# Shuffles of one contiguous run per partition, with the halo kept in the gated values

**Profiler page.** The page is one execution under the profiler, slowest core; times in us unless marked ns, Lnnn a source line. Parts: engine busy times, 40 slices in busy tenths (PEclk is TensorE's granted clock), DMA queues, the critical chain, the costliest instruction groups (busy, mean ns, idle before and its releaser), DMA issues.

```text
span 1801.2 us, 30290 instructions; the slowest of 8 cores (1765.6 to 1801.2 us)
## 1 busy us (share of the span) xinstructions
PE 1627.1 (90%) x8528; PEld 780.7 (43%) x8528; DVE 1192.3 (66%) x2341; ACT 833.1 (46%) x1695; POOL 538.7 (30%) x784
## 2 busy tenths in 40 slices
PE   3789889698769669999899999999999999999997
PEld 1345435354423224444344444444444444444433
DVE  4465556474753537777797877878778787786763
ACT  3342444154332546666555445454454544544431
POOL 5655515554200000000143333333223333333320
PEclk9778799899889879999999999999999999999999
DMA  7567888647764786566654454555555545453412
GB/s 173 109 138 132 191 165 154 177 147 152 183 163 158 166 189 181 179 175 177 238 161 175 127 189 151 160 186 153 183 158 158 184 151 192 158 150 125 139 71 85
DMA packets 172486, 288.30 MB, mean 160 GB/s; under 512 B 111904, under 2 KB 114080, under 8 KB 171040
## 3 DMA queue, kind: packets, MB, share of 16 engines
q1 hardware_dynamic: 162624, 236.41, 43.0%
q0 software_dynamic: 4512, 31.07, 11.9%
q10 hardware_dynamic: 5184, 18.88, 3.5%
HBM read 241.86 MB, written 61.87 MB: 169 GB/s over the span
## 4 chain that ended last, share of the span: by engine, by line
PE 71%; DMA 12%; DVE 5%; SPq 5%; issue 4%; ACT 2%; DVEq 0%; ACTq 0%; POOLq 0%; POOL 0%
PE pmb L269 69%; DMA t<-t 5%; DMA x<-t 5%; SPq L1118 5%; DMA t<-x 3%; DVE t L804 1%; PE pmb L317 1%; ACT t L516 1%; PE ptb L388 1%; DVE t L761 0%; PE ptb L277 0%; DVE t L766 0%; DVE t L807 0%; ACT t L471 0%; ACT t L482 0%
## 5 line engine op out<-in xcount | busy, mean ns | idle before, releaser
L269 PE MATMUL pmb<-t,t 128*128 128x512 bf16 x6816 | 1525.2, 386 | 108.2 <-DMA t<-t 70.5
L269 PEld LDWEIGHTS pmb<-t,t 128*128 128x128 bf16 x6816 | 672.2, 99 | 932.3 <-issue 199.1
L1023 POOL TENSOR_TENSOR t<-t 128x512 bf16<-128x512 f32 x176 | 231.2, 1313 | 400.7 <-ACT t L554 347.8
L804 DVE SCALAR_TENSOR_TENSOR t<-pmb,t,t 128x511 f32<-128x511 f32 x352 | 261.9, 744 | 105.3 <-POOL t L1015 81.3
L548 ACT ACTIVATE t<-pmb,t 128x512 f32<-128x512 f32 x352 | 274.8, 785 | 77.2 <-PE pmb L269 77.1
L807 DVE SCALAR_TENSOR_TENSOR t<-pmb,t,t 128x510 f32<-128x510 f32 x352 | 263.3, 748 | 38.5 <-DVE t L804 2.3
L766 DVE TENSOR_TENSOR t<-pmb,t 128x512 f32<-128x512 f32 x192 | 130.7, 687 | 155.7 <-PE pmb L269 155.6
L471 ACT ACTIVATE t<-t 128x1024 bf16<-128x1024 f32 x132 | 139.3, 1055 | 188.5 <-DVE t L766 161.3
L1015 POOL TENSOR_TENSOR t<-t,t 128x2 f32<-128x2 f32 x264 | 68.6, 260 | 440.0 <-ACT t L548 372.5
L554 ACT ACTIVATE t<-t 128x512 f32<-128x512 f32 x176 | 110.6, 628 | 73.4 <-DVE t L807 73.2
L547 ACT COPY t<-pmb 128x2 f32<-128x2 f32 x264 | 41.4, 157 | 170.4 <-PE pmb L269 170.1
(11 more groups left out here) (84 smaller groups left out, 908.5 us busy)
## 6 DMA issues: line engine op xcount, KB each, us to landing
t<-wub SPq DMA_DIRECT2D x176, 512.0 KB, 3.8
t<-x SPq DMA_DIRECT2D x128, 512.0 KB, 5.4
x<-t SPq DMA_DIRECT2D x64, 512.0 KB, 3.5
t<-x ACTq DMA_DIRECT2D x32, 512.0 KB, 10.8
out<-t SPq DMA_DIRECT2D x32, 512.0 KB, 5.0
wub<-w_up POOLq DMA_DIRECT2D x4, 2816.0 KB, 31.7
t<-t SPq DMA_DIRECT2D x256, 32.0 KB, 3.8
t<-w_down POOLq DMA_DIRECT2D x1, 5632.0 KB, 42.1
```

The lines of the kernel that those rows point to most:

```text
L269: ins = e.matmul(out, lhsT=l, rhs=r, start=(i == 0), stop=(i == n - 1))
L804: e.scalar_tensor_tensor(out=a[:, 1:512], in0=bk[:, 0:511], scalar=vcol(V_FW + ch * 3 + 1), in1=a[:, 1:512], op0=ALU.mult, op1=ALU.add).th ...
L1023: e.tensor_tensor(out=actT[b % 2][:, j, :], in0=aGV[n % NA][:, 0, :], in1=aGV[n % NA][:, 1, :], op=ALU.mult).then_inc(*fgt.ev((b, j)))
```

**Timings so far.**

- time, median of 3 runs: 1795.95 us (1792.12 to 1797.11)
- the profiled execution's own time: 1802.73 us
- its span, slowest core (core 1): 1801.2 us
- spans of the eight cores: 1765.6 to 1801.2 us
- PE busy: 1627.1 us (90%)
- DVE, ACT, POOL busy: 1192.3, 833.1, 538.7 us
- DMA packets: 172486, of which under 512 B 111904
- transfers t<-t on SyncE's queue: 256 of 32.0 KB, 3.8 us to landing

**Reference program.**

```python
def conformer_conv_mixer(u, dw_w, dw_b, ln_g, ln_b):      # u: columns of h @ w_in
    val, gate = jnp.split(u, 2, axis=-1)                  # 512 channels each
    h = val * jax.nn.sigmoid(gate)
    h = causal_depthwise_conv(h, dw_w, dw_b)              # width 31
    h = layernorm(h, ln_g, ln_b)
    return jax.nn.silu(h)

# one layer; the sequence has 2048 tokens, the model 1024 channels
y_conv = conformer_conv_mixer(u_conv, ...)
y_pool = pooling_mixer(u_pool, pool_w, pool_scale)
x = x + jnp.concatenate([y_conv, y_pool], axis=-1) @ w_out
x = x + memory_cross_attention(rmsnorm(x), mem_n, w_q, w_kv, w_o)
x = x + conv_ffn(rmsnorm(x), w_up, dw_w, dw_b, w_down)
return rmsnorm(x, norm_final_g)
```

**Modification.** A block's gated values are stored as `glT[partition, p, c, 136]`, with each run of 128 positions behind the 8 halo columns of the convolution, where before the halo stood in `Z` alone. VectorE fills the halo (zeros at a sequence's start, else the last 8 columns of the block before) ahead of the block's first gating; GpSimd's halo into `Z` is gone, with the wait on it in `shuffle_z` and in the convolution. Each transfer of `shuffle_z` then moves one run of 4 x 136 values (1088 bytes) per partition in place of four of 256 bytes. `yT` holds its first half as `[partition, token group, channel tile x 128]`, so a transfer of `shuffle_y` moves one run of 1024 bytes in place of four of 256, and the output projection reads its tiles from there.

```diff
--- before.py
+++ after.py
@@ -128,7 +128,7 @@
         w_in = alloc([128, 12, KD, 128], BF16, o)
         hT = alloc([128, 2, KD, BT], BF16, o)
         th = alloc([128, 2, BT], F32, o)
-        glT = alloc([128, 4, BT], BF16, o)
+        glT = alloc([128, 4, 4, 136], BF16, o)
         xin = alloc([128, 4, D], F32, o)
         upT = alloc([128, 4, 4, 132], F32, o)
         tmp = alloc([128, 2, 4, 132], F32, o)
@@ -308,7 +308,6 @@
                     e.wait_ge(*cwd.at("all"))
                     e.wait_ge(*cwv.at("all"))
                 e.wait_ge(*d_Z[b % 2].at(b))
-                e.wait_ge(*zhal.at(b))
                 for q in range(4):
                     bk = bank(("conv", b, q), hc_, (b, q))
                     for k in range(4):
@@ -331,7 +330,8 @@
                     e.wait_ge(*d_y.at(b))
                 i, hf = g // 2, g % 2
                 bk = bank(("wout", b, g), xw, (b, g))
-                mms(bk[:], [(yT[:, k, i * 128:(i + 1) * 128], w_out[:, k, hf * 512:(hf + 1) * 512]) for k in range(KD)]).then_inc(*m_wout.ev((b, g)))
+                mms(bk[:], [(yT[:, i, k * 128:(k + 1) * 128] if k < 4 else yT[:, k, i * 128:(i + 1) * 128], w_out[:, k, hf * 512:(hf + 1) * 512])
+                            for k in range(KD)]).then_inc(*m_wout.ev((b, g)))
 
             def keys(b):
                 e.wait_ge(*te.at(("mem", 3)))
@@ -702,13 +702,23 @@
                                 in1=vcol(V_CW + ct * NJ * 4, NJ * 4).unsqueeze(2).to_broadcast([128, NJ * 4, 32]),
                                 op=ALU.mult).then_inc(*cwv.ev(ct if ct < 15 else "all"))
 
+            def halo(b):
+
+                if b:
+                    e.wait_ge(*d_Z[(b - 1) % 2].at(b - 1))
+                if b % BPS == 0:
+                    e.memset(glT[:, :, :, 0:8], 0.0).then_inc(*zhal.ev(b))
+                else:
+                    e.tensor_copy(glT[:, :, :, 0:8], glT[:, :, :, 128:136]).then_inc(*zhal.ev(b))
+                e.wait_ge(*zhal.at(b))
+
             def glu_out(b, c):
                 e.wait_ge(*th_.at((b, c)))
                 e.wait_ge(*m_val.at((b, c)))
-                if b and c == 0:
-                    e.wait_ge(*d_Z[(b - 1) % 2].at(b - 1))
-                e.scalar_tensor_tensor(out=glT[:, c, :], in0=th[:, c % 2, :], scalar=1.0, in1=PB["val", b, c][:],
-                                       op0=ALU.add, op1=ALU.mult).then_inc(*glu.ev((b, c)))
+                if c == 0:
+                    halo(b)
+                e.scalar_tensor_tensor(out=glT[:, :, c, 8:136], in0=th[:, c % 2, :].rearrange("p (a m) -> p a m", a=4), scalar=1.0,
+                                       in1=PB["val", b, c][:].rearrange("p (a m) -> p a m", a=4), op0=ALU.add, op1=ALU.mult).then_inc(*glu.ev((b, c)))
 
             def conv_out(b, q):
                 e.wait_ge(*m_conv.at((b, q)))
@@ -981,15 +991,6 @@
                     e.wait_ge(*pled.at((b, 3)))
                     e.memset(upT[:, :, :, 0:4], 0.0).then_inc(*uhal.ev(b + 1))
 
-            def halo(b):
-                if b >= 2:
-                    e.wait_ge(*m_conv.at((b - 2, 3)))
-                if b % BPS == 0:
-                    e.memset(Z[:, b % 2, :, 0:8], 0.0).then_inc(*zhal.ev(b))
-                else:
-                    e.wait_ge(*d_Z[(b - 1) % 2].at(b - 1))
-                    e.tensor_copy(Z[:, b % 2, :, 0:8], Z[:, (b - 1) % 2, :, 128:136]).then_inc(*zhal.ev(b))
-
             def halo_taps(b, part):
 
                 h = NFF // 2
@@ -1078,7 +1079,6 @@
                     for i in range(2):
                         e.dma_start(out=wk[:, :, i * 512:(i + 1) * 512], in_=dw_k[:, :, i * 512:(i + 1) * 512]).then_inc(*d_wk[i].ev(0, 16))
                     e.dma_start(out=wqt[:], in_=dw_qt).then_inc(*d_wqt.ev(0, 16))
-                halo(it)
                 tree(it)
                 if 1 <= it <= 4:
                     cast_wup(it - 1)
@@ -1103,11 +1103,10 @@
                 e.wait_ge(*glu.at((b, 3)))
                 if b >= 2:
                     e.wait_ge(*m_conv.at((b - 2, 3)))
-                    e.wait_ge(*zhal.at(b - 1))
                 for p in range(4):
                     for q in range(4):
-                        e.dma_start(out=Z[p * 32:(p + 1) * 32, b % 2, q * 4:(q + 1) * 4, 8:136],
-                                    in_=glT[q * 32:(q + 1) * 32, :, p * 128:(p + 1) * 128]).then_inc(*d_Z[b % 2].ev(b, 16))
+                        e.dma_start(out=Z[p * 32:(p + 1) * 32, b % 2, q * 4:(q + 1) * 4, :].rearrange("c k m -> c (k m)"),
+                                    in_=glT[q * 32:(q + 1) * 32, p].rearrange("c k m -> c (k m)")).then_inc(*d_Z[b % 2].ev(b, 16))
 
             def shuffle_y(b):
                 e.wait_ge(*yln.at((b, 3)))
@@ -1115,8 +1114,8 @@
                     e.wait_ge(*m_wout.at((b - 1, 7)))
                 for p in range(4):
                     for q in range(4):
-                        e.dma_start(out=yT[q * 32:(q + 1) * 32, 0:4, p * 128:(p + 1) * 128],
-                                    in_=ysl[p * 32:(p + 1) * 32, q * 4:(q + 1) * 4, :]).then_inc(*d_y.ev(b, 16))
+                        e.dma_start(out=yT[q * 32:(q + 1) * 32, p, :],
+                                    in_=ysl[p * 32:(p + 1) * 32, q * 4:(q + 1) * 4, :].rearrange("c k m -> c (k m)")).then_inc(*d_y.ev(b, 16))
 
             def load_wup(n):
                 j = n % NFF
```

**After the run.** Change in run time: -0.54%.

| | before | after |
|---|---|---|
| time, median of ten executions each | 1791.71 us | 1783.78 us |
| ratio, 95% interval | | 0.9946 (0.992 to 0.9972) |
| the profiled execution's own time | 1802.73 us | 1783.27 us |
| its span, slowest core | 1801.2 us (core 1) | 1781.4 us (core 3) |
| PE busy | 1627.1 us | 1610.8 us |

The kernel is 0.54% faster, 9.7 us by the ratio. In some executions one die runs at a lower clock and the kernel takes longer (1973.31 us in one of the ten after); these are left out of every ratio. The two profiled executions lie 19.5 us apart, more than the medians, so single times of these two traces are read with care; where it matters, means over the eight cores are used.

A forecast was written before the change was run, and what follows sets the result against it. It took TensorE's 70.5 us of waits for the y shuffle, in the mixers' first 560 us of 1,796 us, as the bound. Savings of 12 us, 10 us and nearly 19.4 us, about 41 us, gave 1,755 us (1,728 to 1,783).

The forecast's parts named there:

- if one run per partition brings the shuffle to that price: Y shuffle before each output projection: an issue falls from 592 ns to the 333 ns of loads with contiguous rows.
- 16 x 0.26 = 4.1 us per shuffle: Y shuffle: its 16 transfers, issued one after another, are all issued 4.1 us sooner.
- The microsecond that the landing was to lose: Y shuffle's landing, 4.3 us in the median: loses a microsecond or so with a quarter of the packets.
- That is 5 us on each of about seven shuffles.: Token mixers: sooner issue and shorter landing together give 5 us on each y shuffle on the chain of waits.
- The 12 us forecast for the crowded shuffles: Three or four y shuffles where a store takes 30.43 us to land: only 3 us counted for each, 12 us.
- the 10 us for two others: Two y shuffles outside the stretch of competing transfers: 5 us each, 10 us.
- TensorE's longest wait, 19.4 us, goes nearly whole.: Seventh y shuffle: issued by about 482 us, ahead of weight loads from near 487 us, it saves nearly all 19.4 us.
- VectorE's halo and the z shuffle lie off the path: Halo copy: eight small VectorE operations, under 2 us, off the path; z shuffle gains, but TensorE does not wait for it.
- The way to a slower kernel: Seven shuffles: 1 KB packets land 2 us later beside weight loads, issues unchanged, giving 1,810 us; chance of slower 0.04.

**Why the prediction had the direction right and the size wrong.**

It forecast 1,755 us (1,728 to 1,783), a gain of 41 us; the kernel took 1783.78 us beside 1791.71 us before, 9.7 us by the ratio.

**The cause of the gain.** The part of it that the runs tie to the change is one shuffle in eight. The seventh y shuffle is issued as two weight loads begin, and its last transfers take turns with their packets, one for one (221 to 220 in 20 us before, 176 to 176 in 16 us after). With 1 KB packets in place of 256 bytes the same bytes take a quarter of the data packets, and the landing after its last issue fell from 22.8 to 12.3 us (mean of eight cores); the step to the next shuffle fell from 56.1 to 46.3 us, 9.8 of the 16.3 us by which the mixer stage ended earlier in the profiled executions. The other 6.5 us are not shown to be the change's: the granted clock differed between those two executions (0.90 and 0.92 in the six steps up to that shuffle). With the y shuffle alone changed the ratio was 0.989 (0.9835 to 0.9945), with the z shuffle and the halo alone 0.9995 (0.9964 to 1.0027), and with neither, but with the two weight loads held back until that shuffle had landed, 0.9938 (0.9914 to 0.9963), beside 0.9946 of the whole change.

**The step that failed: "if one run per partition brings the shuffle to that price".** The prediction took a shuffle's issues, sixteen in a row, to become cheaper with one run per partition. It set an issue of four runs at 592 ns beside a load of contiguous rows at 333 ns, and took the number of runs for the difference. The two also differed in partitions (32 and 128) and in memory (on-chip on both sides; from device memory). With one run the issue took 577 ns; with 128 partitions on chip 608 ns; with 32 partitions and the source in device memory 427 ns. The runs were worth 15 ns (10 to 18 ns, core by core), the memory 164 ns. So 16 x 0.26 = 4.1 us per shuffle was 16 x 0.015 = 0.24 us. The microsecond that the landing was to lose with a quarter of the packets did not come either: its median went from 4.4 to 4.8 us (mean of eight cores). From its first issue to its last landing each of the first six shuffles became 0.8 us shorter (110.0 to 105.1 us for the six, means of eight cores).

**"That is 5 us on each of about seven shuffles."** The prediction put the issues on the path in every step. This would have failed even at the lower price. With four transfers of 128 partitions per shuffle in place of sixteen of 32, twelve issues of about 0.6 us, some 7 us, went from every shuffle, and the kernel gained 9.8 us in all over the y shuffle alone. In the first four shuffles, where the weight cast shares the engines, the landings grew as the issues went (median 8.1 to 11.6 us on the slowest cores), and TensorE's waits for them stayed (23.6 us, beside 22.7 with the y shuffle alone on the same chip, means of eight cores); in the others TensorE's own work came to the end of the chain. The issues' share of the chain (16.4% of 500 us) was not what could be gained: where they went, the landings or TensorE's work took their place. The 12 us forecast for the crowded shuffles and the 10 us for two others met 4.7 us over the six steps to the seventh shuffle, and even this is not clear of the scatter: those steps took 332.2 to 336.6 us in the three kernels with the old y shuffle and 328.9 to 332.2 us in the three with 16 transfers of 1 KB, and TensorE's waits for the first six shuffles were 29.7 to 29.8 us in the former and 26.0 to 32.9 us in the latter.

**"TensorE's longest wait, 19.4 us, goes nearly whole."** The prediction gave this wait to the seventh shuffle. It is a misread row: the 19.4 us come under the same name, a transfer from on-chip to on-chip, but lie behind the mixers, where attention waits for a transposed tile. TensorE's waits of the kernel before, 570 to 680 us:

```profile
PE pmb L269 <- DMA t<-t: 19.4, 1, 19.4
```

The kernel after has the same wait there, 20.8 us. The view of the y shuffle's own line gives it 51.1 of the 70.5 us, and 14.7 us for the seventh (8.4 us after the change, on that execution's slowest core). That term also counted on the shuffle being ahead of the weight loads by its earlier issue; it was not (last issue at 472.7 us, first weight packet at 473.4 us, where it had been 485.7 and 487.0 us): the loads wait for the last convolution, and that came earlier too. Only the fewer packets helped. And it could not give more: with the weight loads held back and the landing at 1.3 us, before or after the change, the step stays at 46 to 47 us, as TensorE then does not wait for this shuffle at all.

**What held.** The direction; the place (a y shuffle that stands in line with weight loads); that VectorE's halo and the z shuffle lie off the path (ratio 0.9995 with them alone). The way to a slower kernel, 1 KB packets landing later beside the weight loads, did not come: beside `w_v` and `w_o` they land earlier. Beside the weight cast of the first four shuffles they do land later: a shuffle's last landing came 3.8 to 8.3 us after its last issue, where it had been 2.5 to 4.5 us (means of eight cores).

**What to carry to other kernels.**

Before a price is taken from another row, list all in which the two rows differ; here runs, partitions and kind of memory changed together, and the one that the change touched carried 15 of the 259 ns. Split a wait by where it lies before it is spent: one name held the shuffles and an attention wait, and a view over a narrower window would have shown it. Where a small transfer lands late, look at what shares its engines at that moment, and count packets there and not bytes: fewer and larger ones helped here, and so did one wait that lets the large load start later. Before a gain between two traces is given to the change, compare the granted clock in the same steps.

**What the hardware showed that was not expected.**

- The time that the queue spends on an issue did not follow the size of the transfer: 32 KB in 128 packets 592 ns, 32 KB in 32 packets 577 ns, 128 KB over 128 partitions 608 ns, all on chip and on the slowest core (by core 590 to 603, 576 to 592 and 587 to 634 ns); 427 ns with the source in device memory, 333 ns for 512 KB loaded from there.
- Two queues with work on the same engines took turns packet by packet, whatever the packets' size: 221 of 256 bytes to 220 of 16 KB in 20 us, and 176 of 1 KB to 176 of 16 KB in 16 us, completions counted.
- Undisturbed, 256-byte and 1 KB packets land alike on chip: with the weight loads held back, the median from issue to landing of the seventh shuffle is 1.9 us with either. The Trainium skill, page "DMA: Bandwidth & Descriptors", section "Why small descriptors are slow (HBM only)", says that transfers between on-chip buffers do not suffer the penalty that small descriptors have elsewhere, and the trace agrees for an idle moment. Beside the weight loads the size did matter: there the transfers with 256-byte packets took up to 26.9 us, and those with 1 KB packets up to 19.9 us.
